# Issuing the copies of the kept window state in the projection stage, paced by its steps, in place of the routing stage

## The chip, the cores and the metric

The kernel runs on one core of a Trainium2 chip. The metric is the device time of one execution in microseconds (us), as a median of repeated runs. The core has a matrix engine (PE, and PEld for its weight loads), a vector engine (DVE), a scalar engine (ACT), GpSimd (POOL) and a sync engine (SP). Transfers issued by any of them run on the same 16 DMA engines; the profile keeps those issued by POOL (q0) and those issued by SP (q1) apart.

## The reference, cut to what matters

One inference step of a decoder layer, for a prompt of 1024 tokens and 8 sample groups of 4 tokens:

```
h_in    = rms_norm(x) @ w_in                 # 3072 columns: qa, ka, va, qb, kb, vb (512 each)
qa, ka, qb, kb are normalised per head
h       = x + [ A(qa,ka,va) ; B(qb,kb,vb) ] @ w_out
y       = h + PEER(rms_norm(h))              # picks 16 of 128x128 experts per head and token
b_k_sample = concat(state_b_k, kb)[:, -2048:]   # the window buffer, moved on by 4 rows
b_v_sample = concat(state_b_v, vb)[:, -2048:]
```

The last two lines are what the change is about: of each of the 8 groups' window buffers (2048 rows of 512 numbers, keys and values apart) 2044 rows are kept and move up by 4, and the 4 new rows follow. The kept rows are input data and depend on nothing that the kernel computes. No other part of the kernel reads the two outputs.

## The kernel before

The program is a row of stages with a barrier of all engines between them: constants, **projection** (`project`), a small column of constants, attention of the prompt and of mixer A's samples (`attend_both`), attention of mixer B's samples (`attend_sample`), **routing** (`mix_and_route`), spreading the gates, and the experts.

`project` makes `h_in` in 54 steps: six column segments c = 0 to 5 of 512 columns (qa, ka, va, qb, kb, vb), and in each of them nine tiles of 128 rows. A step is 24 products on PE (line 247), counted by the semaphore `made`. What follows a step differs by segment:

- Segments 0 and 3 (Q) and 1 and 4 (K): ACT copies the product out (L375, L376), DVE normalises it into `h_normed` (L313, L316), PE transposes that, ACT copies the result into `qk_T` (L384), and SP stores `qk_T` (L212). In K segments SP also stores `h_normed` itself (L210).
- Segments 2 and 5 (V): ACT copies the product into `h_rows` (L376), and SP stores that (L206).

Each of `h_normed`, `qk_T` and `h_rows` has three buffers: tiles 0 to 7 use the first two in turn, tile 8 has the third. So a buffer is written again two steps after it was filled, and these waits keep it until its store has landed:

```
since(dve, hn_stored[slot], stores(K, c, m, slot))     # before L313
since(act, qkT_stored[slot], stores(QK, c, m, slot))   # before L384
since(act, h_stored[slot], stores(V, c, m, slot))      # before L376
```

Each engine works through its instructions in order. On DVE the low half of the next x tile (`x_lo`, L293) stands ahead of the normalisation of the step before it; on ACT the high half (`x_hi`, L360) stands ahead of the copies of the step before it. PE's next products need both. SP also loads the weights of segment c + 2 (L194) after the second tile of segment c.

In `mix_and_route` nine tiles of 128 rows go through a front part on PE and ACT and a selection on DVE. When the residual sum `h` of tile b is there (L1622), POOL issues, for group b, a copy of the kept key rows and one of the kept value rows (4 MB each, from HBM to HBM, as 64 rows of 65,408 bytes, L1317), and behind each the four new rows (8 KB, L1318). This happens for tiles 0 to 7; tile 8 has no copies. SP stores each tile's `h` (L1448) and for five tiles the transposed normalised rows (L1451).

Of the kernel before, what the change touches and what calls it, by code (L numbers as in the profile page):

```python
# [20 lines left out]
DB, DQ = 8, 4  # L21
NS = DB * DQ
NT = SEQ + NS
TILES = -(-NT // P)
TP = TILES * P
COLS = 3072
SEG = 512
# [4 lines left out]
PAST, PAGE, STATE = 4096, 128, 2048  # L32
# [10 lines left out]
def since(eng, sem, value):  # L43

    if not isinstance(value, int) or value > 0:
        eng.wait_ge(sem, value)
# [35 lines left out]
            sp.wait_ge(pad_zeroed, 16)  # L82


def project(nc, io, sems, ident, bank):


# [4 lines left out]
    with ExitStack() as ctx:  # L92
# [31 lines left out]
        xT_in_psum, xn_ready = sems("xT_in_psum"), sems("xn_ready")  # L124
        x_hi, x_lo = sems("x_hi_ready"), sems("x_lo_ready")
        made = sems("products_made")
        squared = sems("h_squared")
        h_ready = sems("h_ready")
        hss_ready, hstd_ready = sems("hss1_ready"), sems("hstd1_ready")
# [92 lines left out]
        @block.gpsimd  # L222
        def _(pool):
            for t in range(TILES):
                since(pool, xs_ready, t - 1)
                pool.dma_start(x_rows[t % 2][:, :], io["x"][t * P:(t + 1) * P, :]).then_inc(x_loaded[t % 2], 16)

        @block.tensor
        def _(pe):
# [1079 lines left out]
LAST = PAIRS - HALFK  # L1309


def move_state(pool, io, which, b, moved):

    state, out, new = (io[name] for name in (("state_k", "win_k_out", "kb"), ("state_v", "win_v_out", "vb"))[which])
    kept = (STATE - DQ) * SEG
    src, dst = state[b, :, :].rearrange("s c -> (s c)"), out[b, :, :].rearrange("s c -> (s c)")
    pool.dma_start(dst[0:kept].rearrange("(a c) -> a c", a=64), src[DQ * SEG:].rearrange("(a c) -> a c", a=64)).then_inc(moved, 16)  # L1317
    pool.dma_start(out[b, STATE - DQ:, :], new[SEQ + b * DQ:SEQ + (b + 1) * DQ, :]).then_inc(moved, 16)  # L1318


# [8 lines left out]
def mix_and_route(nc, io, sems, ident, bank, weights, chosen, picksT, tiles):  # L1329
# [4 lines left out]
    with ExitStack() as ctx:  # L1334
# [3 lines left out]
        def sem(name):  # L1338
            return sems(f"{name}_r{tiles[0]}")
# [73 lines left out]
        state_moved = sem("state_k_moved")  # L1413
# [55 lines left out]
        @block.gpsimd  # L1469
        def _(pool):  # L1470
            if tiles[0] == 0:
                for b in range(DB):
                    pool.wait_ge(h_ready, b + 1)
                    move_state(pool, io, 0, b, state_moved)
                    move_state(pool, io, 1, b, state_moved)
                pool.wait_ge(state_moved, 64 * DB)

        @block.tensor
        def _(pe):
# [856 lines left out]
def build(nc, io):  # L2336

    with ExitStack() as ctx:
# [15 lines left out]

        phase(load_constants, ident)
        phase(project, ident, bank)
        phase(lambda_column, neg_lam)
        phase(attend_both, ident, bank, neg_lam)
# [140 lines left out]
```

## Time and profile before

| | |
|---|---|
| median of 3 runs | 3653.86 us (3652.3 to 3659.3) |
| the profiled execution, its own time | 3652.65 us |
| its span, first to last instruction | 3651.1 us |
| mean granted clock of PE | 0.947 of full speed |
| PE / DVE / ACT / POOL busy | 87% / 73% / 33% / 35% of the span |
| moved by DMA | 992.99 MB, of it 595.57 MB by q0 and 383.53 MB by q1 |

The stages can be told apart by the lines that run in them: projection to 362 us, attention to 1095, routing to 1595, then gates and experts. The change touches the first and the third. A stage's end is set by its own slowest chain, so the whole-kernel busy shares say nothing of either; the windows by stage do.

### The profile page before, as it was taken

The page shows a single profiled execution, that of the slowest core. Times are in us where ns is not written, and L with a number is a line of the kernel's source. Part 1 is how long each engine was busy: PE and PEld are TensorE (multiplying, and loading weights), DVE is VectorE, ACT ScalarE, POOL GpSimd, SP SyncE. Part 2 cuts the span into 40 slices and gives each one's busy share as a digit, 9 for nine tenths or more (in the row PEclk, how much of TensorE's full clock was granted, in tenths as well). Part 3 has the DMA queues.
Part 4 walks back from the last instruction along what each step waited for, and adds up shares of the span by engine and source line. Part 5 has one row for each costly group of instructions (what it writes and reads, how often), then busy time and mean ns, then how long its engine had stood idle before and what let it go on. Part 6 is the DMA issues. An engine that isn't in the chain of part 4 may idle for free. (4 is left out here: it accounts for less than half of the span.)

```text
span 3651.1 us, 58247 instructions
## 1 busy us (share of the span) xinstructions
PE 3166.3 (87%) x20243; PEld 2654.9 (73%) x20243; DVE 2670.5 (73%) x6372; ACT 1197.9 (33%) x2259; POOL 1278.4 (35%) x1214
## 2 busy tenths in 40 slices
PE   7999588999366787737669999999999999999998
PEld 5777355666244565537559899899899899999997
DVE  6553455333123888899759898898898898998988
ACT  5443244444122223249722222122222232232231
POOL 0000122222220000000045665665656656656654
PEclk9999899999678888879979999999999999999999
DMA  4312789887675566307799999999999999999997
GB/s 147 119 64 75 249 270 332 287 286 254 239 278 191 197 213 231 121 2 212 216 365 352 343 350 344 354 346 355 351 340 343 354 351 343 351 350 336 351 348 270
DMA packets 400254, 992.99 MB, mean 272 GB/s; under 512 B 37890, under 2 KB 160740, under 8 KB 398756
## 3 DMA queue, kind: packets, MB, share of 16 engines
q0 software_dynamic: 150048, 595.57, 45.0%
q1 hardware_dynamic: 247636, 383.53, 30.8%
q10 hardware_dynamic: 2368, 11.54, 0.8%
q8 instruction: 85, 1.39, 0.2%
q14 instruction: 117, 0.96, 0.1%
HBM read 911.56 MB, written 146.44 MB: 290 GB/s over the span
## 5 line engine op out<-in xcount | busy, mean ns | idle before, releaser
L2123 PE MATMUL banks<-x_hi,u_hi 128*128 128x320 f32 x2048 | 633.9, 310 | 52.7 <-DVE x_lo L2219 52.7
L2123 PE MATMUL banks<-x_hi,u_lo 128*128 128x320 f32 x2048 | 633.8, 309 | 0.0
L2123 PE MATMUL banks<-x_lo,u_hi 128*128 128x320 f32 x2048 | 633.7, 309 | 0.0
L2084 POOL DMA_INDIRECT uv_row<-in_v_rows,expert_tok x384 | 492.9, 1284 | 353.8 <-DVE y_tok L2273 245.2
L2084 POOL DMA_INDIRECT uv_row<-in_u_rows,expert_tok x384 | 499.1, 1300 | 298.5 <-DVE dots L2247 198.3
L2273 DVE SCALAR_TENSOR_TENSOR y_tok<-uv_row,share,y_tok 128x1024 f32<-128x1024 f32 x415 | 532.7, 1284 | 2.6 <-DMA uv_row<-in_v_rows,expert_tok 0.5
L2247 DVE CUSTOM_DVE_ANT_0 uv_row<-uv_row,x_tok 128x1024 f32<-128x1024 f32 x416 | 507.4, 1223 | 0.5 <-issue 0.5
L2140 PE MATMUL banks<-v_hi,coef_hi 128*128 128x512 f32 x1280 | 499.6, 390 | 5.8 <-issue 5.1
L2140 PE MATMUL banks<-v_lo,coef_hi 128*128 128x512 f32 x1280 | 499.4, 390 | 0.0
L2140 PE MATMUL banks<-v_hi,coef_lo 128*128 128x512 f32 x1280 | 498.9, 390 | 0.0
L2123 PEld LDWEIGHTS banks<-x_hi,u_hi 128*128 128x128 f32 x2048 | 385.4, 188 | 54.1 <-DVE x_lo L2219 52.9
L2123 PEld LDWEIGHTS banks<-x_lo,u_hi 128*128 128x128 f32 x2048 | 385.4, 188 | 1.2
L2123 PEld LDWEIGHTS banks<-x_hi,u_lo 128*128 128x128 f32 x2048 | 385.3, 188 | 0.0
L2187 ACT CAST coef_hi<-gelu 128x640 fp32r<-128x640 f32 x128 | 93.2, 728 | 877.0 <-DVE gelu L2236 877.0
L635 POOL DMA_DIRECT2D values_ps<-in_cache_v x256 | 138.7, 542 | 426.1 <-issue 417.7
L2140 PEld LDWEIGHTS banks<-v_hi,coef_hi 128*128 128x128 f32 x1280 | 240.9, 188 | 55.6 <-issue 6.3
L2140 PEld LDWEIGHTS banks<-v_hi,coef_lo 128*128 128x128 f32 x1280 | 241.0, 188 | 50.4
L2140 PEld LDWEIGHTS banks<-v_lo,coef_hi 128*128 128x128 f32 x1280 | 241.0, 188 | 48.9
L2213 ACT ACTIVATE gelu<-banks 128x320 f32<-128x320 f32 x256 | 112.2, 438 | 420.4 <-PE banks L2123 412.0
L1827 PE MATMUL banks<-gated_i,onehot_i 128*128 128x128 f32 x1280 | 163.5, 282 | 90.5 <-DVE gated_i L1815 50.8
L2290 DVE TENSOR_TENSOR y_dense<-y_dense,banks 128x512 f32<-128x512 f32 x192 | 131.9, 687 | 146.1 <-PE banks L2140 144.2
L1827 PEld LDWEIGHTS banks<-gated_i,onehot_i 128*128 128x128 f32 x1280 | 151.1, 194 | 103.2 <-issue 103.2
(254 smaller groups left out, 5403.2 us busy)
## 6 DMA issues: line engine op xcount, KB each, us to landing
keys_ps<-in_cache_k SPq DMA_DIRECT2D x256, 256.0 KB, 4.9
values_ps<-in_cache_v POOLq DMA_DIRECT2D x256, 256.0 KB, 4.6
uv_raw<-in_u SPq DMA_DIRECT2D x128, 512.0 KB, 6.5
uv_raw<-in_v SPq DMA_DIRECT2D x128, 512.0 KB, 6.6
scratch_gates<-stage SPq DMA_DIRECT2D x10, 4096.0 KB, 23.1
gates<-scratch_gates SPq DMA_DIRECT2D x128, 320.0 KB, 6.1
out_win_k_out<-in_state_k POOLq DMA_DIRECT2D x8, 4088.0 KB, 15.8
out_win_v_out<-in_state_v POOLq DMA_DIRECT2D x8, 4088.0 KB, 27.3
```

What stands on the lines that cost most here:

```text
L635: pool.dma_start(vbuf[r][:, i, :], io["cache_v"][ds(page, 1), :, :].rearrange("a p c -> (a p) c")).then_inc(v_loaded[r], 16)
L1827: ins = nc.tensor.matmul(bank[:, 2 * (g % 4) + j // 4, (j % 4) * P:(j % 4 + 1) * P], row1[g % RING][:, j, :], row2[g % RING][:, j, :], sta ...
L2084: pool.indirect_dma_start(out=rows[n % ROWS][:, :], out_offset=None, in_=io["u_rows" if kind == "u" else "v_rows"], in_offset=bass.Indirec ...
L2123: ins = nc.tensor.matmul(bank[:, c, 0:CH], u[r][a][:, k * P:(k + 1) * P], x2[b][:, k, c * CH:(c + 1) * CH], start=(k == 0 and a == b), sto ...
L2140: ins = nc.tensor.matmul(to, coef[j][a][:, q * P:(q + 1) * P], v[j][b][:, cols], start=(j == 0 and a == b and (first or not held)), stop=( ...
L2187: nc.scalar.copy(coef[i % BLK][0][:, :], w[i % 2][:, :]).then_inc(coef_hi, 1)
L2213: nc.scalar.activation(w[i % 2][:, c * CH:(c + 1) * CH], bank[:, c, 0:CH], ACT.Gelu).then_inc(gelu_done, 1)
L2247: nc.vector.tensor_tensor_reduce(rows[n % ROWS][:, :], rows[n % ROWS][:, :], x_tok[q % 2][:, :], 1.0, 0.0, ALU.mult, ALU.add, dots[:, grp ...
L2273: nc.vector.scalar_tensor_tensor(out, row, by, out, ALU.mult, ALU.add).then_inc(unit_done, 1)
L2290: nc.vector.tensor_tensor(out, out, bank[:, 2 + n % 2, :], ALU.add).then_inc(y_added, 1)
```

## The change

The function that moved the state is cut in two. `move_kept_rows` issues the 4 MB copy; it is called from POOL's part of `project`, after the nine loads of x tiles, each call behind a wait on `made`: 9 and 11 finished steps for group 0, 14 and 16 for group 1, and so on by fives to 44 and 46 for group 7. At its end POOL waits until all 16 copies have landed. `move_new_rows` issues the 8 KB store and stays in `mix_and_route`.

```diff
+def move_kept_rows(pool, io, which, b, moved):
+
+    state, out = (io[name] for name in (("state_k", "win_k_out"), ("state_v", "win_v_out"))[which])
+    kept = (STATE - DQ) * SEG
+    src, dst = state[b, :, :].rearrange("s c -> (s c)"), out[b, :, :].rearrange("s c -> (s c)")
+    pool.dma_start(dst[0:kept].rearrange("(a c) -> a c", a=64), src[DQ * SEG:].rearrange("(a c) -> a c", a=64)).then_inc(moved, 16)
...
             for t in range(TILES):
                 since(pool, xs_ready, t - 1)
                 pool.dma_start(x_rows[t % 2][:, :], io["x"][t * P:(t + 1) * P, :]).then_inc(x_loaded[t % 2], 16)
+            for b in range(DB):
+                for which in range(2):
+                    pool.wait_ge(made, TILES + 5 * b + 2 * which)
+                    move_kept_rows(pool, io, which, b, kept_moved)
+            pool.wait_ge(kept_moved, 32 * DB)
...
-def move_state(pool, io, which, b, moved):
...
-    pool.dma_start(dst[0:kept].rearrange("(a c) -> a c", a=64), src[DQ * SEG:].rearrange("(a c) -> a c", a=64)).then_inc(moved, 16)
+def move_new_rows(pool, io, which, b, moved):
...
     pool.dma_start(out[b, STATE - DQ:, :], new[SEQ + b * DQ:SEQ + (b + 1) * DQ, :]).then_inc(moved, 16)
...
                 for b in range(DB):
                     pool.wait_ge(h_ready, b + 1)
-                    move_state(pool, io, 0, b, state_moved)
-                    move_state(pool, io, 1, b, state_moved)
-                pool.wait_ge(state_moved, 64 * DB)
+                    move_new_rows(pool, io, 0, b, state_moved)
+                    move_new_rows(pool, io, 1, b, state_moved)
+                pool.wait_ge(state_moved, 32 * DB)
```

Only POOL's order changes. This is POOL's row in the projection stage before: a barrier (L2352), the loads of x tiles, and the barrier at the stage's end.

```order
L2352 ISA [waits barrier_Pool_Activation_PE_DVE_SP_gather]
L222 UNCONDITIONAL_BRANCH [waits barrier_Pool_Activation_PE_DVE_SP_gather]
L226 DMA x_rows<-in_x 128x1024 x2
L226 DMA x_rows<-in_x 128x1024 [waits xs_ready] x7
L92 UNCONDITIONAL_BRANCH
L2352 ISA [waits barrier_Pool_Activation_PE_DVE_SP_gather] x2
```

And the same place in the changed program, where lines stand some 10 lower; between the first two copies and the last wait stand seven more such pairs.

```order
L2363 ISA [waits barrier_Pool_Activation_PE_DVE_SP_gather]
L231 UNCONDITIONAL_BRANCH [waits barrier_Pool_Activation_PE_DVE_SP_gather]
L235 DMA x_rows<-in_x 128x1024 x2
L235 DMA x_rows<-in_x 128x1024 [waits xs_ready] x7
L90 DMA out_win_k_out<-in_state_k 64x16352 [waits products_made]
L90 DMA out_win_v_out<-in_state_v 64x16352 [waits products_made]
...
L100 UNCONDITIONAL_BRANCH [waits kept_rows_moved]
L2363 ISA [waits barrier_Pool_Activation_PE_DVE_SP_gather] x2
```

The copies stand behind all nine loads, and each waits for the count of finished products (`products_made` is `made`). In the routing stage, this is POOL's row before for the last group, up to the stage's end:

```order
L1317 DMA out_win_k_out<-in_state_k 64x16352
L1318 DMA out_win_k_out<-out_kb 16x128
L1317 DMA out_win_v_out<-in_state_v 64x16352
L1318 DMA out_win_v_out<-out_vb 16x128
L1334 UNCONDITIONAL_BRANCH
L2352 ISA x2
```

and the same in the changed program:

```order
L1329 DMA out_win_k_out<-out_kb 16x128
L1329 DMA out_win_v_out<-out_vb 16x128
L1345 UNCONDITIONAL_BRANCH
L2363 ISA x2
L2079 UNCONDITIONAL_BRANCH
```

Of each group's four issues the two large ones are gone from here.

## Rows read from the trace of the kernel before

**Rows 1.** Windows: us, PE, PEld, DVE, ACT, POOL busy, PEclk, DMA share, GB/s.

```profile
98.00:323.00 225.00, 217.19 (x1005) 178.52 (x1004) 123.31 (x154) 104.87 (x164) 0.00 (x0) 1.00 0.29 94
1471.00:1515.00 44.00, 36.45 (x191) 28.05 (x192) 38.70 (x196) 13.68 (x32) 1.96 (x4) 0.85 0.64 227
1515.00:1560.00 45.00, 24.10 (x155) 21.95 (x153) 38.39 (x195) 11.16 (x21) 0.00 (x0) 0.77 0.08 24
```

**Rows 2.** Waits, routing stage: who waited for what, us in total, times, longest.

```profile
POOL out_win_k_out L1317 <- DVE h_rows_r L1622: 368.2, 8, 48.7
ACT squares_r L1538 <- DMA mixed_rows_r<-scratch_mix: 22.1, 1, 22.1
```

**Rows 3.** The page's DMA issues: count, KB each, median us to landing.

```profile
out_win_k_out<-in_state_k POOLq DMA_DIRECT2D x8, 4088.0 KB, 15.8
out_win_v_out<-in_state_v POOLq DMA_DIRECT2D x8, 4088.0 KB, 27.3
```

**Rows 4.** Tile `scratch_h_rows` alone, in windows 1120:1130 and 1520:1530 (tiles 0, 8).

```profile
L1448 SPq DMA_DIRECT2D scratch_h_rows<-h_rows_r x1: 431/431/431, 1126.8 to 1126.8; - x1
DMA to landing us min/median/max: 23.9/23.9/23.9
...
L1448 SPq DMA_DIRECT2D scratch_h_rows<-h_rows_r x1: 320/320/320, 1521.7 to 1521.7; - x1
DMA to landing us min/median/max: 2.6/2.6/2.6
```

**Rows 5.** DMA queues, window 1130:1133: packets, MB, share of 16 engines.

```profile
q0 software_dynamic: 16, 1.05, 93.6%
q1 hardware_dynamic: 16, 0.07, 5.3%
```

**Rows 6.** The same, window 1154:1156.

```profile
q1 hardware_dynamic: 896, 0.54, 88.2%
```

**Rows 7.** DMA in the projection, window 98:362.

```profile
scratch_qkT<-qk_T SPq DMA_DIRECT2D x28, 256.0 KB, 2.5
```

**Rows 8.** Timelines of ACT, DVE and SP around one K step: start, duration.

```profile
119.93 0.60 ACT L375 ACTIVATE squares<-banks 128x512 f32<-128x512 f32 x1 [2.45 <-PE banks L247]
122.60 0.69 DVE L313 TENSOR_TENSOR h_normed<-h_rows,h_rstd 128x512 f32<-128x512 f32 x1 [0.24 <-DVE h_rstd L307]
127.79 0.57 ACT L384 COPY qk_T<-banks 128x512 f32<-128x512 f32 x1
128.38 0.34 SPq L210 DMA_DIRECT2D out_ka<-h_normed  x1
128.77 0.43 SPq L212 DMA_DIRECT2D scratch_qkT<-qk_T  x1
134.41 0.69 DVE L313 TENSOR_TENSOR h_normed<-h_rows,h_rstd 128x512 f32<-128x512 f32 x1 [0.22 <-DVE h_rstd L307]
139.61 0.57 ACT L384 COPY qk_T<-banks 128x512 f32<-128x512 f32 x1
```

**Rows 9.** The same around a V step.

```profile
163.11 0.59 ACT L376 COPY h_rows<-banks 128x512 f32<-128x512 f32 x1 [4.04 <-PE banks L247]
163.72 0.34 SPq L206 DMA_DIRECT2D out_va<-h_rows  x1
174.06 0.59 ACT L376 COPY h_rows<-banks 128x512 f32<-128x512 f32 x1 [3.98 <-PE banks L247]
```

**Rows 10.** Lines, window 0:520: busy us, mean ns, idle before, by whom.

```profile
L360 ACT CAST x_hi<-xn_T 128x1024 fp32r<-128x1024 f32 (+1 forms) x54 | 56.6, 1049 | 4.8 <-DVE xn_T L284 4.8
L293 DVE TENSOR_TENSOR x_lo<-xn_T,x_hi 128x1024 fp32r<-128x1024 f32 x54 | 66.0, 1221 | 62.2 <-ACT x_hi L360 62.2
```

**Rows 11.** PE after a pause in routing: its timeline, then windows (PEclk third last).

```profile
1129.35 1.97 PE L1498 MATMUL banks<-ident,h_scaled_r 128*128 128x128 f32 x8 [4.20 <-ACT h_scaled_r L1559]
...
1130.00:1131.00 1.00, 1.00 (x7) 0.50 0.00 0
1135.00:1136.00 1.00, 1.00 (x7) 0.50 2.29 814
```

More of the change, by code:

```diff
@@ L126, in project @@
         made = sems("products_made")
+        kept_moved = sems("kept_rows_moved")
         squared = sems("h_squared")
@@ L1309 @@
 LAST = PAIRS - HALFK
-def move_state(pool, io, which, b, moved):
-    state, out, new = (io[name] for name in (("state_k", "win_k_out", "kb"), ("state_v", "win_v_out", "vb"))[which])
-    kept = (STATE - DQ) * SEG
-    src, dst = state[b, :, :].rearrange("s c -> (s c)"), out[b, :, :].rearrange("s c -> (s c)")
-    pool.dma_start(dst[0:kept].rearrange("(a c) -> a c", a=64), src[DQ * SEG:].rearrange("(a c) -> a c", a=64)).then_inc(moved, 16)
+def move_new_rows(pool, io, which, b, moved):
+    out, new = (io[name] for name in (("win_k_out", "kb"), ("win_v_out", "vb"))[which])
     pool.dma_start(out[b, STATE - DQ:, :], new[SEQ + b * DQ:SEQ + (b + 1) * DQ, :]).then_inc(moved, 16)
```

## The prediction, made before the changed kernel ran

> **What bounds the two stages.** I read the windows by stage first, then the waits, then the DMA queues in short windows, then timelines of single steps. From 98 us on, the point where the first copy would be issued (nine steps done), the projection is held by PE: 217 of 225 us busy at a granted clock of 1.00 (2.4 GHz), with the DMA engines at a share of 0.29 [rows 1]. In the routing stage it is DVE: 38.7 us busy in the window of a tile that has copies, DMA at 0.64, and 38.4 us in that of tile 8, which has none [rows 1]. The copies there cost POOL a wait for DVE and nobody a wait for them; the only DMA that an engine of the stage waited for is the first load of mixed rows, 22.1 us, before any copy is issued [rows 2].
>
> **What the copies do to other transfers.** A copy of 4 MB lands 15.8 us after its issue, and the second of a pair, issued 1.0 us later, after 27.3 [rows 3]: they run one after the other, about 12 us each, with some 2 us before the first byte and 2 us behind the last. In the window 1130 to 1133 q0 moved 16 packets and 1.05 MB, so 65 KB in a packet, one on each of the 16 engines, for 93.6% of 3 us, or 2.8 us; I take 2.9 in round numbers, so that a copy is 4 packets on each engine (64 rows over 16), 12 us. In the same window q1 moved also 16 packets, of 4 KB [rows 5]. So an engine alternates: one large packet of the copy, one small packet of SP's queue, whatever their sizes. A store issued then gets one packet per engine for each 2.9 us. The store of `h` shows what it comes to: 128 rows, 8 packets an engine, landed 23.9 us after issue beside the copies and 2.6 us after it without them [rows 4]; 8 x 2.9 is 23. The store behind it, of 512-byte rows, got through only when the copies were over: 896 packets in 2 us [rows 6]. In the routing stage nobody needs these stores before the next tile, some 48 us on, so the delay is free. In the projection stage it is not.
>
> One rule speaks of this choice. The Trainium skill (DMA: Bandwidth & Descriptors, section on queues, rings and completion order) has an engine take whole packets in turn from its queues, and says that a packet is typically 9 to 17 descriptors. If a row of a store is one descriptor, as 4 KB in a trace packet says here, the 8 of a store would go in one turn, which [rows 5] contradict with 16 against 16; by the rule the stores below would wait some 3 us, and the sum would be no change.
>
> **What is removed.** From the routing stage, 16 issues on POOL, which only waits there for DVE [rows 2], and 192 us of DMA work that hides under DVE. DVE is as busy with copies as without, and no wait ends on them, so I take nothing; the bound above nothing is the rival below. The 8 KB stores stay. Both waits at stage ends are covered: the last copy is issued eight steps before the projection ends, over 40 us against 16 to 28.
>
> **What is added.** 16 x 12 us of copy packets in the stretch in which SP stores every product. What counts is when a store must have landed. Take zero at the end of a step's products (119.93, when ACT begins on them). In a K step `h_normed` is written at +2.7, ACT copies to `qk_T` at +7.9, SP issues the stores at +8.4 and +8.8, and the same buffers are written again two steps later: `h_normed` at +14.5, `qk_T` at +19.7 [rows 8]. So the one store may take 6.0 us and the other 10.8; they take 2.5 or less now [rows 7], which is why nothing waits. In a V step the store is issued 0.6 us after ACT starts to copy and the buffer is written again 10.9 after it [rows 9], so 10.3 are allowed. `h_normed` and V stores are 8 packets an engine (128 rows of 2 KB), `qk_T` stores 32 (512 rows of 512 bytes).
>
> Now put a pair of copies at the end of a step j, time 0. Its packets run from 2 to 14. Two steps later (11.8, since a step is 5.9 by the two writes in [rows 8]) the second is issued, and its packets run right behind, 14 to 26.
> - K: the `h_normed` store of step j-1, issued at 2.5, needs 8 small packets, so all of both copies; it lands at 27. DVE wanted the buffer at 8.6 and stands until 27. Then two operations of 0.7 and `x_lo`, 1.2 [rows 10], for PE's step j+3 at 29.6. PE had finished j+2 at 11.8: **18 us** lost.
> - Q: only `qk_T`, 32 packets, 8 of them through by 26, the rest by 28. ACT stands there, then needs 0.6, 1.05 for `x_hi` and 1.2 for `x_lo` [rows 8, 10]: PE goes on at 31. One more step was ready, so it had work until 17.7: **13 us**.
> - V: 8 packets, landed at 27; ACT 0.6, `x_hi`, `x_lo`: 29.9, and three steps of 5.5 were ready, to 16.4: **13.5 us**.
>
> The waits of 9, 14, 19, 24, 29, 34, 39 and 44 steps put two pairs well inside K segments (14, 39), one in V (19), two in Q (29, 34), and three at a change of segment (9, 24, 44). At a change tile 8 has a buffer of its own and the next segment's store goes from others, so a stall needs more delay; I take half there: 9, 7 and 9. Sum: 36 + 13.5 + 26 + 25 = 100 us.
>
> PE's clock comes on top. After a pause of 4.2 us in the routing stage the granted clock was 0.50, that is 1.2 GHz, from 1130 on and still in the microsecond to 1136 [rows 11]. Six us at half speed lose 3 us of work; I add 3 for the five full stalls, 15. Bounds: nothing if the clock stays, 24 for eight.
>
> The sum for the likeliest case is 3652.65 + 100 + 15 = 3768 against the profiled execution; the median of the runs stands 1.2 above that, so I say **3768** for it too, leaving the rest to rounding. Bound below: if the stalls overlap so well that only throughput counts, the 225 us from 98 to 323 hold 0.29 x 225 = 65 us of SP's packets and 192 of copies, 257 in 225 [rows 1]: +32, 3686. Bound above: every pair at the K price and 3 for the clock, 8 x 21 = 168: 3821.
>
> **Rivals.**
> - *Stores slip between the copies* (not slower). If an engine took several small packets in a turn, 8 would go in one and 32 in a few; a store waits one large packet, 2.9 us, under the 6.0 and 10.8 allowed, PE never stops, and routing gains nothing: 3654. It decides from the point where a store in flight beside a copy lands within 6 us. For it: only DMAs of 4 KB and 512-byte rows were seen beside a copy, none of 2 KB. Against it: 16 against 16 [rows 5], 23.9 us [rows 4].
> - *Routing was held up by copies after all* (faster), and the projection hides them. At the most tile windows go down by what DVE idles beside copies, 44 - 38.7 = 5.3 us, for eight tiles 42: 3612. Against it: tile 8, without copies, idles 45 - 38.4 [rows 1].
> - *Throughput alone*: 3686. For it: the copies are paced by the steps, so a stalled PE issues none and SP's queue drains. Against it: a pair's second copy is issued before the stall begins, or in it.
> - *Dear stalls*: 3821. For it: segment changes may give no relief, since the weight load of 64 packets an engine also stands in SP's queue ahead of stores there.
>
> That the copies end last in the stage, so that POOL's wait holds the barrier, would need the last one to take over 40 us; none took 28.
>
> **How the numbers follow.** Chances: the forecast 0.66, throughput alone 0.11, dear stalls 0.11, stores slip through 0.08, routing gains 0.04. Faster, same and slower are told apart at 0.2% of the time, 7 us, about what a measurement of this kernel can tell: faster 0.04, same 0.08, slower 0.88. The range takes in the throughput case and most of the dear one: 3683 to 3815, leaving out the two last rivals and part of the dear case, under 2 in 10.
>
> **What the profile after would show.** Right: the projection stage ends 90 to 130 us later (near 475), routing keeps its length of 500 us; DVE L313 and ACT L384 and L376 wait for their stores, 12 to 20 us at a time; `out_ka` and `out_kb` stores take up to 25 us to land; PE's granted clock drops in the stage; the routing stage's `h` stores land in under 4 us for all tiles. Wrong: stores of the projection landing within 6 us beside a copy, or PE still over 95% busy there; a routing stage shorter by more than 5 us would fault the zero in it.

## The result and the profile after

The changed kernel takes 3736.94 us (median of 4 runs, 3730.25 to 3744.39) against 3655.53 for the kernel before, measured beside it: a ratio of 1.0223 with a 95% interval of 1.0199 to 1.0246, or 81 us slower. The profiled execution is the longest of the four, 3744.39 us, 91.7 above the profiled one of before.

Where the 91.7 lie is read from three markers. POOL's clearing of `q_ps`, the first work behind the projection, starts at 370.44 us before and at 457.40 after: +87.0. From there to the first load of the routing stage it is 725.5 us before and 733.3 after, and from that load to the end 2555.2 and 2552.1. The routing stage itself, from its first load to that of the next stage, takes 501.6 and 500.2. So it is the projection that grew, and the routing stage has given nothing back that could be told from noise. The two windows show the projection as a whole, before and after (columns as in [rows 1]; the 1512 PE instructions are all of the projection's in both).

```profile
0.00:370.00 370.00, 326.81 (x1512) 268.84 (x1512) 191.01 (x244) 166.78 (x259) 5.14 (x13) 0.99 0.30 100
```

```profile
0.00:457.00 457.00, 350.01 (x1512) 282.44 (x1512) 190.50 (x244) 166.49 (x259) 13.17 (x29) 0.91 0.67 228
...
140.00:160.00 20.00, 13.46 (x52) 10.50 (x51) 5.49 (x9) 5.59 (x10) 0.50 (x1) 0.83 1.05 362
160.00:180.00 20.00, 18.80 (x88) 14.90 (x86) 13.18 (x15) 11.33 (x15) 0.50 (x1) 1.00 0.56 188
...
1565.00:1609.00 44.00, 37.00 (x192) 28.20 (x192) 38.69 (x198) 13.68 (x32) 0.96 (x2) 0.85 0.12 37
1609.00:1654.00 45.00, 23.56 (x154) 21.80 (x152) 38.38 (x196) 11.16 (x21) 0.00 (x0) 0.76 0.08 24
```

The same 1512 instructions keep PE busy 23 us longer (350.0 against 326.8, granted clock 0.91 against 0.99), and PE stands idle 107 us where it stood 43: +64. Together that is the stage's 87. The last two lines of the second fence answer to those of [rows 1]: the window of a tile of the routing stage has its DMA share down from 0.64 to 0.12, and DVE is busy for 38.7 us as before.

The waits of the projection name what PE stands for (us in total, times, longest).

```profile
PE banks L261 <- DVE x_lo L307: 47.0, 13, 15.5
...
ACT h_rows L390 <- DMA out_va<-h_rows: 31.2, 2, 21.6
...
PE banks L270 <- DVE h_normed L330: 24.0, 5, 6.6
DVE h_normed L327 <- DMA out_ka<-h_normed: 22.8, 4, 8.6
ACT qk_T L398 <- DMA scratch_qkT<-qk_T: 18.3, 3, 9.3
DVE h_normed L327 <- DMA out_kb<-h_normed: 17.6, 2, 9.6
```

DVE and ACT wait for stores to leave `h_normed`, `qk_T` and `h_rows`, none of which was waited for before, and PE waits for what stands behind them. The DMA issues of after, to be held against [rows 3]: the second copy of a pair lands after 18.3 us in place of 27.3, and a store of `out_ka` has a median of 10.7 us to landing. Before, that store took 2.1 us, as the last line shows.

```profile
out_win_k_out<-in_state_k POOLq DMA_DIRECT2D x8, 4088.0 KB, 15.8
out_win_v_out<-in_state_v POOLq DMA_DIRECT2D x8, 4088.0 KB, 18.3
...
out_ka<-h_normed SPq DMA_DIRECT2D x9, 256.0 KB, 10.7
```

```profile
out_ka<-h_normed SPq DMA_DIRECT2D x9, 256.0 KB, 2.1
```

The timeline holds every stop of PE of over 2 us between 98 and 457 us (last brackets: idle time before, and for whom), and around the second one the copies, the store and the wait that make it.

```profile
125.51 1.11 PE L270 MATMUL banks<-ident,h_normed 128*128 128x128 f32 x4 [6.65 <-DVE h_normed L330]
...
134.56 0.50 POOL L90 DMA_DIRECT2D out_win_k_out<-in_state_k  x1 [27.49 <-PE banks L261]
137.00 0.34 SPq L219 DMA_DIRECT2D out_ka<-h_normed  x1
146.38 0.50 POOL L90 DMA_DIRECT2D out_win_v_out<-in_state_v  x1 [11.31 <-PE banks L261]
150.93 0.69 DVE L327 TENSOR_TENSOR h_normed<-h_rows,h_rstd 128x512 f32<-128x512 f32 x1 [8.14 <-DMA out_ka<-h_normed]
152.48 1.11 PE L270 MATMUL banks<-ident,h_normed 128*128 128x128 f32 x4 [6.41 <-DVE h_normed L330]
...
207.41 0.76 PE L261 MATMUL banks<-w_hi,x_hi 128*128 128x512 f32 x1 [15.47 <-DVE x_lo L307]
240.40 0.79 PE L261 MATMUL banks<-w_hi,x_hi 128*128 128x512 f32 x1 [3.16 <-DVE x_lo L307]
258.49 0.47 PE L261 MATMUL banks<-w_hi,x_hi 128*128 128x512 f32 x1 [3.10 <-DVE x_lo L307]
294.89 0.77 PE L261 MATMUL banks<-w_hi,x_hi 128*128 128x512 f32 x1 [6.58 <-DVE x_lo L307]
307.70 0.79 PE L261 MATMUL banks<-w_hi,x_hi 128*128 128x512 f32 x1 [5.26 <-DVE x_lo L307]
353.91 1.11 PE L270 MATMUL banks<-ident,h_normed 128*128 128x128 f32 x4 [6.33 <-DVE h_normed L330]
367.19 1.11 PE L270 MATMUL banks<-ident,h_normed 128*128 128x128 f32 x4 [4.41 <-DVE h_normed L330]
418.31 0.77 PE L261 MATMUL banks<-w_hi,x_hi 128*128 128x512 f32 x1 [7.55 <-DVE x_lo L307]
```

The ten stops sum to 64.9 us, about the idle time gained; before there was none of over 2 us. So the price can be told pair by pair, a stop being put down to the copies that ran just before it (the two other columns belong to experiments below):

| pair issued at step | segment | forecast | after | pair together | together, three buffers |
|---|---|---|---|---|---|
| 9 | change | 9 | 6.7 | 6.6 | 5.1 |
| 14 | K | 18 | 6.4 | 19.1 | 13.0 |
| 19 | V | 13.5 | 15.5 | 14.6 | 9.2 |
| 24 | change | 7 | 3.2 + 3.1 | 15.9 | 13.2 |
| 29 | Q | 13 | 6.6 | 12.6 | 8.5 |
| 34 | Q | 13 | 5.3 | 17.0 | 9.0 |
| 39 | K | 18 | 6.3 + 4.4 | 18.9 | 13.1 |
| 44 | change | 9 | 7.6 | 7.6 | 2.7 |
| sum | | 100.5 | 64.9 | 112.3 | 73.8 |

Together the K and Q pairs cost 29 us where 62 were forecast, and V and the changes 36 where 38.5 were. The DMA queues show why, in windows of the second pair, a K pair (packets, MB, share of 16 engines): one in the first copy, two of 1 us between the copies, one in the second.

```profile
q0 software_dynamic: 16, 1.05, 103.0%
q1 hardware_dynamic: 15, 0.03, 3.2%
...
q1 hardware_dynamic: 369, 0.29, 86.3%
...
q1 hardware_dynamic: 395, 0.37, 105.4%
...
q0 software_dynamic: 16, 1.05, 97.7%
q1 hardware_dynamic: 15, 0.02, 1.4%
```

In 143 to 146 and 151 to 154 one packet of a copy goes with one of SP's queue, 16 against 15, as in [rows 5]. But from 148 to 150 no packet of a copy starts: by the packet records, 14 of the 16 engines are through with the first copy by 148.3 and the last at 149.6, and the second copy's first packet starts at 150.4. In these 2 us SP's queue drains 764 packets, 48 an engine, where the `h_normed` store needs 8 and the `qk_T` store 32. So the store issued at 137.00 is down by 150.93 and not behind the second copy, which lands at 164.4.

### The profile page after: what moved, and what is told of

It reads as the page before. It is cut to its first block and busy times, and to the rows that moved or that the text cites. A ratio compares the mean times of both kernels' runs of the same rounds, so it can differ in the third digit from the quotient of the medians.

```text
span 3742.8 us, 58248 instructions
## 1 busy us (share of the span) xinstructions
PE 3193.0 (85%) x20243; PEld 2670.6 (71%) x20243; DVE 2669.8 (71%) x6372; ACT 1197.6 (32%) x2259; POOL 1280.1 (34%) x1214
## 5 line engine op out<-in xcount | busy, mean ns | idle before, releaser
L261 PE MATMUL banks<-w_hi,x_hi 128*128 128x512 f32 x432 | 181.3, 420 | 54.1 <-DVE x_lo L307 53.7
## 6 DMA issues: line engine op xcount, KB each, us to landing
out_win_v_out<-in_state_v POOLq DMA_DIRECT2D x8, 4088.0 KB, 18.3
```

The lines of the kernel that those rows point to most:

```text
L261: ins = nc.tensor.matmul(bank[:, slot, :], x[slot][a][:, k, :], w[c % 2][b][:, k // KH, k % KH, :], start=(k == 0 and a == b), stop=(k == ...
```

## The experiments

Each kernel was timed beside the kernel before on the same chip; the ratios are to that.

**1. No copies at all.** The kernel before without the 16 copies; the kept rows of the two window outputs are not written.

```diff
...
-    pool.dma_start(dst[0:kept].rearrange("(a c) -> a c", a=64), src[DQ * SEG:].rearrange("(a c) -> a c", a=64)).then_inc(moved, 16)
...
-                pool.wait_ge(state_moved, 64 * DB)
+                pool.wait_ge(state_moved, 32 * DB)
```

> The kernel before with the 16 copies left out altogether (the kept rows of the two window outputs are not written). Theory of packets in turn: the copies cost the routing stage nothing, so 3655 as before, within 4 us. Rival, copies hold the routing stage: 10 to 40 us less.

3655.55 us, a ratio of 1.0006 (0.9997 to 1.0016). The copies cost the routing stage nothing, so no place that they are moved to could have made the kernel faster by taking them away there.

**2. A pair together.** Both copies of a group at step 9 + 5b, so that the second runs right behind the first for certain.

```diff
-                    pool.wait_ge(made, TILES + 5 * b + 2 * which)
+                    pool.wait_ge(made, TILES + 5 * b)
```

> The changed kernel with both copies of a group issued at the same step (9, 14, 19 and so on). In the changed kernel the second copy of a pair starts 1 to 3 us after the first has ended, and some thousand packets of SP's queue go through in that gap. Theory of packets in turn with that gap: without it a K or Q pair costs its full 13 to 18 us, so 15 to 30 us more than the changed kernel, 3752 to 3767. Rival, only throughput counts: the same 3737, since the same bytes go in the same stretch.

3785.08 us, 1.0362 (1.0344 to 1.0379): +132, above what was expected; throughput alone is out. Its stops are the table's fifth column. Three of the eight, with the DVE wait behind the first of them:

```profile
164.27 0.69 DVE L327 TENSOR_TENSOR h_normed<-h_rows,h_rstd 128x512 f32<-128x512 f32 x1 [20.83 <-DMA out_ka<-h_normed]
165.82 1.11 PE L270 MATMUL banks<-ident,h_normed 128*128 128x128 f32 x4 [19.07 <-DVE h_normed L330]
...
220.22 0.77 PE L261 MATMUL banks<-w_hi,x_hi 128*128 128x512 f32 x1 [14.61 <-DVE x_lo L307]
...
403.96 1.11 PE L270 MATMUL banks<-ident,h_normed 128*128 128x128 f32 x4 [18.93 <-DVE h_normed L330]
```

With no gap the K pairs cost 19.1 and 18.9 (forecast 18) and the V pair 14.6 (13.5). So the arithmetic of the forecast holds for copies that run back to back in K and V segments, and the gap is what the change was spared by. The excess sits where half a price had been taken for a change of segment (15.9 at step 24) and in one Q pair (17.0), and the trace shows why. At step 24 ACT waited for an `out_va` store, and PE stopped 16.0 us after the copies were issued, as in the forecast's V case (16.4): the change of segment, three steps on, gave no relief. At step 34, between the end of ACT's wait (354.31) and PE's next product (360.21), ACT and DVE split the weights of the next segment, 1.90 and 2.29 us, ahead of `x_hi` and `x_lo`: 5.9 us, where the other Q pair took 3.2.

**3. No pacing.** All copies at step 9.

```diff
-                    pool.wait_ge(made, TILES + 5 * b + 2 * which)
+                    pool.wait_ge(made, TILES)
```

> The changed kernel with all 16 copies issued after 9 steps. Theory of packets in turn: the copies run end to end for 190 us, in which SP's queue gets 64 packets per engine, less than two K steps of stores; PE stands for nearly all of it, 150 to 175 us more than before, 3805 to 3830. Rival, only throughput counts: SP's 65 us of packets and the copies' 190 us fit beside each other, 30 to 80 us more than before, no worse than the changed kernel.

3842.76 us, 1.0509 (1.0491 to 1.0526): +190, a little above the expected, and the rival's +30 to +80 is out. One wait, of 189.1 us, holds nearly the whole run of copies, 16 x 12 = 192 us; and over 100 us in which stores were always waiting (120 to 220), the queues moved packet for packet, 636 against 636:

```profile
DVE h_normed L327 <- DMA out_ka<-h_normed: 197.0, 3, 189.1
...
q0 software_dynamic: 636, 33.16, 99.5%
q1 hardware_dynamic: 636, 0.32, 1.1%
```

**4. Rows of 4 KB.** The copy written as 1024 consecutive rows in place of 64.

```diff
-    pool.dma_start(dst[0:kept].rearrange("(a c) -> a c", a=64), src[DQ * SEG:].rearrange("(a c) -> a c", a=64)).then_inc(moved, 16)
+    pool.dma_start(dst[0:kept].rearrange("(a c) -> a c", a=1024), src[DQ * SEG:].rearrange("(a c) -> a c", a=1024)).then_inc(moved, 16)
```

> The changed kernel with each copy as 1024 rows of 4,088 bytes and not 64 of 65,408. Theory of packets in turn: the stores of 8 packets go through in 2 us, but the transposed rows are 32 packets of 512 bytes a step, and one for one with 4 KB packets of 0.2 us they take 7.5 us of every 5.9 us step; SP's queue still falls behind while a copy runs, and 50 to 90 us of loss stay. Rival, it is the length of a large packet that holds a store: nearly all of the loss goes, 3655 to 3670. Rival, throughput: no change, 3737.

3742.46 us, 1.0251 (1.0234 to 1.0268), and the packets are still of 65 KB (16 with 1.05 MB in 143 to 146): consecutive rows were joined, so the edit changed nothing and says nothing of packet size. It is of use as a second profile of what the changed kernel does. Its profiled execution took 3728.99 us, and its projection ended at 446.90, +76.5: there all of the loss is the projection's. Its V pair stopped PE for 2.94 and 4.59 us, against 15.47 in the profile above, and its Q pairs for 2.53 and 2.41, against 6.58 and 5.26. So the price of a pair in the table is that of one execution, and the V and Q pairs can come out at about half of it.

**5. Half the copies.** Keys in the projection, one copy every five steps; values in the routing stage.

```diff
-                for which in range(2):
-                    pool.wait_ge(made, TILES + 5 * b + 2 * which)
-                    move_kept_rows(pool, io, which, b, kept_moved)
-            pool.wait_ge(kept_moved, 32 * DB)
+                pool.wait_ge(made, TILES + 5 * b)
+                move_kept_rows(pool, io, 0, b, kept_moved)
+            pool.wait_ge(kept_moved, 16 * DB)
...
+                    move_kept_rows(pool, io, 1, b, state_moved)
...
```

> The changed kernel with only the eight key copies in the projection stage, one per five steps, and the eight value copies in the routing stage as before. Theory of packets in turn: a copy alone holds a store of 8 packets until its own 12 us are over and not for 24; K pairs lose some 6 us, V and Q some 2, with a little clock on top: 18 to 32 us more than before, 3671 to 3685. Rival, loss in proportion to the bytes moved: half of the 84, 3695.

3684.90 us, 1.0083 (1.0066 to 1.0100): +31, within the expected; a price in proportion to the bytes, 40, is outside the interval (24 to 37). PE stopped five times, for 7.0 and 6.0 us at the K copies, 4.6 at a Q copy, and 2.7 and 3.6 in the V segment at steps 19 and 24. The K stops are as long as those of the changed kernel (6.4, 6.3 and 4.4): with a gap behind it, a copy of a K pair acts as a lone one.

**6 to 8. Small packets.** Rows taken in a strided order so that they can't be joined: 512 packets of 8 KB a copy in place of 64 of 65 KB. First in the changed kernel, then with the keys alone moved, then in the kernel before (timed once).

```diff
-    pool.dma_start(dst[0:kept].rearrange("(a c) -> a c", a=64), src[DQ * SEG:].rearrange("(a c) -> a c", a=64)).then_inc(moved, 16)
+    rows = "(a r c) -> r a c"
+    pool.dma_start(dst[0:kept].rearrange(rows, a=64, r=16), src[DQ * SEG:].rearrange(rows, a=64, r=16)).then_inc(moved, 16)
```

> The changed kernel with each copy's 1024 rows of 4,088 bytes taken in an order in which no two neighbours follow each other in memory, so that they cannot be joined (in the run with 1024 rows in order the packets stayed at 65 KB). Theory of packets in turn: stores of 8 packets no longer wait long, but 32 packets of 512 bytes one for one with packets of 0.2 us take longer than a step, so a backlog grows while the copies run: 50 to 110 us more than before, 3705 to 3765. Rival, a store is held by the length of one large packet: 0 to 15 us, 3655 to 3670.

> Only the key copies in the projection stage, with small packets; the value copies stay in the routing stage, small packets too. Theory of packets in turn: the backlog of one copy is worked off before the next one, 0 to 12 us more than before, 3655 to 3667, and less than with large packets. Rival, loss in proportion to bytes: 42 us more, as with large packets.

> The kernel before with small packets, copies in the routing stage. Both theories: no change of time. What is read is the landing of two stores beside the copies: by packets in turn the store of h, 8 packets an engine, falls from 23.9 us to 4 to 6, and that of the transposed rows, 64 packets, from 25 to 15 to 20. If the engines were shared by bytes both would be at 5 to 8.

3977.57 us, 1.0884 (1.0866 to 1.0902); 3782.89, 1.0356 (1.0338 to 1.0373); 3796.92 in the one run, 143 above the median of before on that chip. All three went against every expectation. The queues of the first, in 110 to 115 us:

```profile
q0 software_dynamic: 91, 0.74, 92.0%
q1 hardware_dynamic: 91, 0.05, 10.3%
```

In these 5 us the turn is still one packet for one, 91 against 91, at an eighth of the size. In other stretches with stores waiting SP's queue got less: 74 packets against 153 in 100 to 110, and in experiment 8, from 1190 to 1195, 23 against 81:

```profile
q0 software_dynamic: 81, 0.66, 97.6%
q1 hardware_dynamic: 23, 0.01, 1.3%
```

Why it got less was not tried. And a packet of 8 KB takes 16 x 5 x 0.92 / 91 = 0.81 us of an engine, not the 0.36 that 2.9 us for 65 KB would give, so a copy holds its queue for 32 packets x 0.81 = 26 us in place of 12, and the key copies land after 46.8 us (median). The stalls grow with it. In the kernel before even the routing stage now waits, which it did for no store before:

```profile
ACT x_T_r L1566 <- DMA scratch_x2T<-x_T_r: 146.9, 3, 49.7
```

Of the two landings that experiment 8 was to show, the store of `h` took 5.9 to 6.2 us at every second tile, about as expected, and 18 to 64 at the others, where it stood behind the stores still waiting; the transposed rows took 20 to 96 where 15 to 20 were expected.

Two things follow. What SP's queue gets is not a share of the bytes: in packets it is one for one at best. And the experiments could not do what they were for, a small packet at the same rate: in this order the rate was less than half, and whether small packets at full rate would be harmless stays open. A packet of a store is one of its rows, and a packet of 8,176 bytes here is two rows of the copy; if one row is one descriptor, a turn is one or two descriptors. The Trainium skill (DMA: Bandwidth & Descriptors, section on queues, rings and completion order) has about 9 to 17 descriptors in a typical packet, and neither 16 against 15 nor 91 against 91 bears that out here.

**9 to 11. A third buffer.** If the price is a delay less what the buffers allow, one more buffer must take off one step, about 5.9 us, from each pair. The three buffers were there, the third for tile 8 alone; here the tiles use all three in turn, in three rounds of three. Experiment 9 has both copies of a pair together as in experiment 2, 10 has the copies in the routing stage (the control), and 11 the key copies alone in the projection as in experiment 5.

```diff
...
-        PAIRS = TILES // 2
+        ROUNDS = TILES // 3
...
-            return m * 2 + slot % 2
+            return m * 3 + slot
...
-                for slot in range(2):
+                for slot in range(3):
...
```

> The kernel with both copies of a group issued at the same step, its projection loop written in threes so that the three buffers of each kind are used in turn and a store may take a step longer. Theory of packets in turn: each of the eight stalls gets shorter by one step, 5.5 to 5.9 us, and less clock is lost: of the 132 us of the same kernel with two buffers 65 to 95 stay, 3720 to 3750. Rival, throughput of the DMA engines: no change, 3785.

> The kernel before with the same loop in threes and the copies in the routing stage, as a control. Both theories: nothing waits for a store there, so 3654, within 6 us.

> Only the key copies in the projection stage, at large packets, with the loop in threes. Theory of packets in turn: a store beside one copy lands some 13 to 15 us after issue, and 12 to 17 are now allowed: of the 31 us with two buffers 0 to 12 stay, 3654 to 3666. Rival, throughput: no change, 3685.

3740.42 us, 1.0236 (1.0219 to 1.0253); the control 3649.27, 0.9989 (0.9979 to 0.9998); the keys 3652.65, 0.9997 (0.9988 to 1.0007). Pairs together cost +87 in place of +132, and by the table's last column the stops fell from 112.3 to 73.8. The two K stops of the first:

```profile
163.16 1.12 PE L265 MATMUL banks<-ident,h_normed 128*128 128x128 f32 x4 [12.99 <-DVE h_normed L325]
...
376.98 1.11 PE L265 MATMUL banks<-ident,h_normed 128*128 128x128 f32 x4 [13.07 <-DVE h_normed L325]
```

12.99 and 13.07 against 19.07 and 18.93: one step of 5.9 us less, as the theory says. Over all eight pairs it is 4.8 on average, from 1.5 to 8.0. With lone copies the third buffer covers nearly all of the delay: the stores of `h_normed` are waited for twice, 2.6 and 1.7 us, and the kernel stands 3.4 us above its control where the same copies cost 31 with two buffers. The control's 0.1% is a gain of the loop, not of where the copies stand; no version with copies in the projection beats the kernel before.

## Why the prediction was right, and where it was off

- **Slower, because stores stand behind the copies' packets, one for one:** right. Shown by the queues (16 against 15, and 636 against 636 in experiment 3), the new waits for stores, and by experiments 1 (no gain to be had), 2 and 3 (the price grows as the gaps go), and 9 (it falls by about a step with one more buffer). "Whatever their sizes" is too strong: with packets of 8 KB it was one for one at best.
- **Nothing gained in routing:** right, by the windows and by experiment 1. The `h` stores there were to land in under 4 us; tiles 0 to 7 take up to 5.7 and tile 8 takes 2.6. Nobody waits for them, and the difference was not followed up.
- **100 us of stalls:** too much; 64.9 were measured. The step that failed is "its packets run right behind, 14 to 26". The K and Q pairs account for 33 of the 35.6 us.
  - In the K pairs the second copy was issued 11.8 us after the first, as forecast. But its first packet started 3.9 to 4.0 us after that, and not the 2 that the sum takes, so that the DMA engines were left to SP's queue for some 2 us and the stores of a K step got through: 17.1 us in place of 36.
  - In the Q pairs the second copy was issued 15.7 and 27.3 us after the first, since PE's stops between them, 3.1 and 11.8 us in sum, hold back the step that it waits for. The gap was wider still: 11.9 us in place of 26. That a stalled PE holds back copies was said in the prediction, but for the rival of throughput alone.
  - The V pair has the gap too and cost 15.5. There an `out_ka` and a `qk_T` store of the segment before, 40 packets an engine, stood just ahead of the V store in SP's queue. They landed at 191.1 and 192.0, as the gap ended (the second copy's first packet starts at 190.5), and the V store at 204.2, behind the second copy. In experiment 4's profile, where the same pair cost 7.5, the V store landed at 193.8, just behind that `qk_T` store (193.4): a small shift decides.
  - By the packet records the first packet of a copy starts 1.2 us after its issue in ten of the 16 copies, and 3.4 to 4.0 in the other six, all of them second copies issued 10.9 to 15.7 us after the first (that of the first pair, issued 13.8 us after, was not late). What makes the six late isn't shown by any run.
- **Half price at a change of segment:** 25 forecast, 20.5 measured. For copies back to back it is too low: 30.1 in experiment 2, where step 24 paid in full.
- **15 us for the clock:** too little; 23, near the bound of 24. What was wrong is the number of stops: it had been put on five full stalls at 3 us each, and PE stopped ten times for over 2 us, at 2.3 each. The granted clock is 0.83 from 140 to 160 us, around one stop of 6.4 us, and back at 1.00 from 160 to 180. Runs with short and with long stops come out alike at this price. Over the 1512 instructions PE is busy for 11.5 us more than before with the five stops of experiment 5 (2.7 to 7.0 us long), 16.9 with the eight of experiment 2 (6.6 to 19.1), 18.0 with the eight of experiment 9 and 24.5 with the twelve of experiment 4: 2.0 to 2.3 for each on average. The single stop of 187 us in experiment 3 cost 3.2.
- **The sum:** 100 + 15 forecast, 64 + 23 found in the projection of the profiled execution, +81 in the median of the runs. It came as near as it did in part by luck: the stalls were put 36 too high and the clock 8 too low. The 7.8 us of the attention stage in that execution are not in experiment 4's profile, where the projection alone accounts for the loss.
- **The signs:** the projection ended 87 us later, just short of the 90 to 130. Waits for stores of up to 10 us were the rule in K and Q segments, where 12 to 20 had been said, and up to 21.6 in V. The first copy was issued at 92.8 us and not at 98; nothing in the sum hangs on that.

## What to carry to other kernels

A transfer that "overlaps" still takes turns with the others. Count the packets that a store needs on each engine, multiply by the time of the other queue's packet, and compare that with the time until the store's buffer is written again; the DMA engines' share says nothing of it. With the 65 KB packets here that gave the delay; with those of 8 KB it was only a lower bound. If the product is over, keep large copies apart so that the other queue drains between them, give the buffers one turn more, or leave the copies where stores have a whole tile's time, as here. And before moving work out of a stage, run the stage without it: if that gains nothing there, neither will the move.

## What the runs showed of the hardware beyond this

- Consecutive rows of 4 KB went as packets of 65 KB: the shape that is written does not set the packet when the rows touch (experiment 4).
- Packets of 8 KB, made of two strided rows of 4,088 bytes, took 0.81 us on an engine, 10 GB/s, against some 22 GB/s for 65 KB in 2.9 us. Whether the stride, the row's size or its odd length does it was not tried.
- One packet of each queue in turn held with copy packets of 65 KB over 100 us (636 against 636, experiment 3). With packets of 8 KB it held in one stretch (91 against 91, experiment 6) and not in others (23 against 81, experiment 8).
- Beside its own length, a stop of PE cost 2.0 to 2.3 us of longer busy time on average, in runs with stops of 2.3 to 8 us (experiments 4 and 5) as in runs with stops of up to 19 us (experiments 2 and 9). So many short stops cost more clock than a few long ones.
